# Gate and up products of an FFN as seven block products in place of eight

**Trace summary.** How to read it: one execution, slowest core, us unless ns; L and a number is a source line. 1 busy time by engine, 2 the same in 40 slices (tenths; PEclk the granted TensorE clock), 3 DMA queues, 4 the chain that set the end, 5 groups by cost and what they waited for, 6 DMA issues and landing times.

```text
span 1984.9 us, 33251 instructions
## 1 busy us (share of the span) xinstructions
PE 1869.2 (94%) x13447; PEld 1785.4 (90%) x13447; DVE 686.3 (35%) x885; ACT 620.3 (31%) x842; POOL 703.3 (35%) x366
## 2 busy tenths in 40 slices
PE   6898998988899999999899999999997999999997
PEld 5797888977799999999799999999995999999996
DVE  3626354454422222000544453455444222221002
ACT  3624233242422222112433243333324222222122
POOL 2433424242433333335422332232233433333343
PEclk9999999998999999999899999999997999999998
DMA  5112121211122222222231441343141222222321
GB/s 143 43 33 76 32 75 38 59 54 34 49 83 85 85 78 81 82 83 79 93 108 50 135 114 58 99 125 107 39 137 56 64 85 85 81 78 80 88 79 56
DMA packets 254283, 153.98 MB, mean 78 GB/s; under 512 B 5136, under 2 KB 245525, under 8 KB 254240
## 3 DMA queue, kind: packets, MB, share of 16 engines
q1 hardware_dynamic: 239582, 140.50, 24.8%
q10 hardware_dynamic: 14658, 12.89, 2.0%
HBM read 139.01 MB, written 14.36 MB: 77 GB/s over the span
## 4 chain that ended last, share of the span: by engine, by line
PE 83%; DVE 8%; issue 3%; ACT 3%; POOL 1%; DMA 1%; DVEq 0%; ACTq 0%; SPq 0%; POOLq 0%
PE acc L455 60%; PE acc L476 8%; PE mx L1462 8%; PE mx L834 5%; DVE t L778 1%; PE mx L519 1%; DVE n_xf L578 1%; DVE ca L1233 1%; PE mx L842 1%; DMA x_in<-in_x_sample 0%; DVE vs L1238 0%; ACT L527 0%; PE acc L1611 0%; POOL xn_lo L562 0%; POOL w_lo L448 0%
## 5 line engine op out<-in xcount | busy, mean ns | idle before, releaser
L448 POOL TENSOR_TENSOR w_lo<-raw,w_hi 128x1024 fp32r<-128x1024 f32 (+1 forms) x237 | 563.0, 2376 | 1123.2 <-ACT w_hi L442 1123.2
L455 PE MATMUL acc<-xn_hi,w_hi 128*128 128x288 f32 x2224 | 497.2, 305 | 1.7 <-ACT kb L707 1.3
L455 PE MATMUL acc<-xn_hi,w_lo 128*128 128x288 f32 x2224 | 476.6, 296 | 0.0
L455 PE MATMUL acc<-xn_lo,w_hi 128*128 128x288 f32 x2224 | 475.7, 295 | 0.0
L442 ACT ACTIVATE w_hi<-raw 128x1024 fp32r<-128x1024 f32 (+1 forms) x237 | 246.8, 1042 | 521.2 <-PE acc L455 474.1
L455 PEld LDWEIGHTS acc<-xn_hi,w_hi 128*128 128x128 f32 x2224 | 358.4, 190 | 17.4 <-issue 10.2
L455 PEld LDWEIGHTS acc<-xn_hi,w_lo 128*128 128x128 f32 x2224 | 358.1, 189 | 0.0
L455 PEld LDWEIGHTS acc<-xn_lo,w_hi 128*128 128x128 f32 x2224 | 358.0, 189 | 0.0
L592 DVE TENSOR_TENSOR x<-acc,x 128x576 f32<-128x576 f32 (+1 forms) x112 | 84.9, 758 | 348.8 <-PE acc L455 348.8
L684 DVE TENSOR_TENSOR f_h<-acc,f_g 128x576 f32<-128x576 f32 x44 | 33.4, 758 | 385.2 <-PE acc L455 385.2
L455 PE MATMUL acc<-h_hi,w_hi 128*128 128x288 f32 x704 | 150.8, 295 | 0.0
(11 more groups left out here) (326 smaller groups left out, 2284.5 us busy)
## 6 DMA issues: line engine op xcount, KB each, us to landing
raw<-in_odd_w_in SPq DMA_DIRECT2D x48, 512.0 KB, 5.0
raw<-in_ffn_w_gate SPq DMA_DIRECT2D x44, 512.0 KB, 3.7
raw<-in_ffn_w_up SPq DMA_DIRECT2D x44, 512.0 KB, 3.7
raw<-in_ffn_w_down SPq DMA_DIRECT2D x32, 512.0 KB, 3.7
raw<-in_even_w_in SPq DMA_DIRECT2D x29, 512.0 KB, 4.0
r_s<-in_state_ret SPq DMA_DIRECT2D x8, 1024.0 KB, 6.1
raw<-in_odd_w_out SPq DMA_DIRECT2D x16, 512.0 KB, 3.7
out<-r_s ACTq DMA_DIRECT2D x8, 1024.0 KB, 6.4
```

The lines of the kernel that those rows point to most:

```text
L448: nc.gpsimd.tensor_tensor(w_lo[:, d, 0:n * P], raw[:, s, 0:n * P], w_hi[:, d, 0:n * P].bitcast(F32), ALU.subtract).then_inc(w_ready, 1)
L455: ins = nc.tensor.matmul(out[:, h, :], w, mv[:, h * HALF:(h + 1) * HALF], start=first and n == 0, stop=last and n == 2)
```

**Starting point.**

| | us |
|---|---|
| median of 3 runs | 1988.57 (1984.76 to 1990.84) |
| the profiled execution | 1986.68 |
| its span, first to last instruction | 1984.9 |
| TensorE busy in the span | 1869.2 (94%) |
| VectorE, ScalarE, GpSimd busy | 686.3, 620.3, 703.3 |
| mean granted TensorE clock | 0.975 of 2.4 GHz |

**Reference program.**

```
for i in range(2):
    h = rmsnorm(x, norm_mix[i])
    x = x + (even_mixer(h) if i % 2 == 0 else odd_mixer(h))       # conv + gated DeltaNet / retention
    h = rmsnorm(x, norm_ffn[i])
    x = x + (silu(h @ ffn_w_gate[i]) * (h @ ffn_w_up[i])) @ ffn_w_down[i]
y = rmsnorm(x, final_norm)
```

**Change tried.** A gate tile and an up tile together are a 2 x 2 block matrix: rows are the upper and lower half of the input features (four k-tiles each, ONE and TWO), columns are gate and up. The tokens are a 2 x 2 block matrix too: the two halves of features by LEFT and RIGHT, the two halves of the columns. The product is formed as Winograd's variant of Strassen's algorithm: seven products of half size, of sums of weight blocks and sums of token blocks, and sums of the results. Tile 0 of each layer is still done plainly, units 0 to 20 (tiles 1 to 21) in the new form.

- Sums of weights: four subtractions or additions of 128 x 512 for each unit on VectorE, S1 to S4. Sums of tokens: four of 128 x 1152 once per layer, also VectorE; each is split in high (ScalarE) and low (VectorE).
- Splits per unit: high A (512 columns), B, C, D (1024 each) on ScalarE; low A on GpSimd, low B, C, D on VectorE, where before GpSimd did both low parts.
- TensorE per unit: P1, P4 and P3 of the unit before, P5, P6, P2, P7; 12 matmuls each. P4, P3, P6, P7 add to what a bank holds.
- Results: ScalarE copies PSUM partial results out (s after P1, m after P6, n after P7, 288 columns), VectorE adds them to others (c11, c12, c22), ScalarE takes Silu of c11 and c12, VectorE multiplies (h0, h1).
- h is kept whole in h_raw. Its first 9 tiles (EARLY) are split within the loop, one in two units (high ScalarE, low GpSimd), the other 13 after the loop (high ScalarE, low VectorE), and the down product waits for each of them in its first column.
- The norm before an FFN writes eight buffers n_xf8 in place of four, and its wait for a free one falls away. The first sums and the first A block are made ahead of the norm's end. Bank pair 1 is the first of the down product.

```diff
-    "up0": (FT // 2, (0, 1, 2, 3), (0, 1, 0, 1), (0, 1, 0, 1)),
-    "down0": (KT // 2, (0, 1, 2) * 2, (0, 1, 2) * 2, (0, 1)),
+    "up0": (1, (0, 1), (1, 2), (0, 1)),
+    "down0": (KT // 2, (0, 1, 2) * 2, (0, 1, 2) * 2, (1, 0)),
...
-                if not last and t >= 4:
+                if not last and t >= 4 and k % 2 == 0:
                     dve.wait_ge(q_lo[t % 2], (k * KT + t - 4) // 2 + 1)
...
+        def block_product(pe, out, whi, wlo, at, tokens, start):
+            mhi, mlo = tokens
+            for k in range(KH):
+                block = slice(at.start + k * P, at.start + (k + 1) * P)
+                for n, (w, mv) in enumerate(((whi, mhi), (whi, mlo), (wlo, mhi))):
+                    ins = nc.tensor.matmul(out, w[:, block], mv[:, k, :], start=start and k == 0 and n == 0,
+                                           stop=k == KH - 1 and n == 2, skip_group_check=not start)
...
         def ffn_tensor(pe, layer):
...
+            def P1(u, *names):
+                after(s_pool, u, "loA")
...
+            def P4_and_P3(u, names_4=("P4",), names_3=("P3",)):
+                a, f = banks_of(u)
+                after(s_dve, u, "loD")
+                after(s_act, u, "n")
+                pe.wait_ge(t_lo_ready, 4 * layer + 4)
+                s_pe.done(block_product(pe, a, *slot(SLOT_D), TWO, token_sum(4)[1:], False), *names_4)
+                after(s_dve, u, "c22")
+                s_pe.done(block_product(pe, f, *slot(SLOT_D), ONE, tokens(LOW, RIGHT), False), *names_3)
+
+            def P5_to_P7(u, names_5=("P5",)):
+                a, f = banks_of(u)
+                after(s_dve, u, "loB")
...
+                after(s_act, u, "s")
+                pe.wait_ge(t_lo_ready, 4 * layer + 2)
+                s_pe.done(block_product(pe, a, *slot(SLOT_B), TWO, token_sum(2)[1:], False), "P6")
+                after(s_dve, u, "loC")
+                if u is not first:
+                    after(s_dve, u.plus(-1), "c11")
+                s_pe.done(block_product(pe, P2_OUT, *slot(SLOT_C), TWO, tokens(LOW, LEFT), True), "P2")
+                after(s_act, u, "m")
...
+            unit(pe, up, 0, 0, wait_norm=k)
+            unit(pe, up, 0, 1)
+            emptied(pe, up, 0, 0)
+            P1(first, "P1")
+            P5_to_P7(first, ("P4", "P3", "P5"))
+            emptied(pe, up, 0, 1)
+            with pe.Fori(0, (UNITS - 1) // 2) as i:
+                for c in (1, 2):
+                    u = Unit(c, i)
+                    after(s_dve, u.plus(-2), "h0")
+                    P1(u, "P1")
+                    P4_and_P3(u.plus(-1))
+                    after(s_dve, u.plus(-2), "c12")
+                    P5_to_P7(u)
+            P4_and_P3(end, ("P1", "P4"), ("P3", "P5", "P6", "P2", "P7"))
...
+                            if t == 0 and k2 >= EARLY:
+                                pe.wait_ge(f_lo_vector, layer * (FT - EARLY) + k2 - EARLY + 1)
...
         def ffn_scalar(act, layer):
...
+            def period(u, ahead=True):
+                gate, other = tiles_of(u)
+                before = u.plus(-1)
+                copy_n(before, "n")
+                after(s_dve, u, "S3")
+                s_act.done(split(SLOT_C, gate), "hiC")
+                copy_s(u)
+                if ahead:
+                    hi_a(act, layer, u.plus(1), "hiA")
+                silu_0(before, *(("sg0",) if ahead else ("hiA", "sg0")))
+                after(s_dve, u, "S4")
+                after(s_pe, before, "P3")
+                s_act.done(split(SLOT_D, other), "hiD")
+                silu_1(before, "sg1")
+                copy_m(u, "m")
+                if ahead:
+                    hi_b(u.plus(1), "hiB")
...
             load_table(SILU)
+            hi_b(first, "sg0", "hiD", "sg1", "m", "hiB")
+            hi_of_sum(1)
+            hi_of_sum(3)
+            act.wait_ge(multiplied, plan.summed(up, 0, 0))
+            nc.scalar.activation(f_sg[:, :, :], pair_view(0), ACT.Silu).then_inc(drained[0], 1)
+            hi_of_sum(2)
+            act.wait_ge(multiplied, plan.summed(up, 0, 1))
+            after(s_dve, first, "S3")
+            s_act.done(split(SLOT_C, gate), "n", "hiC")
+            hi_of_sum(4)
+            copy_s(first)
+            hi_a(act, layer, first.plus(1), "hiA")
...
         def ffn_vector(dve, layer):
...
+            def period(u, ahead=True):
+                before, then = u.plus(-1), u.plus(1)
+                C_22(before, "c22")
+                lo_c(u, "loC")
+                if ahead:
+                    sums(then, "S1", "S1")
+                    sums(then, "S2", "S2")
+                H_0(before, *(("h0",) if ahead else ("S1", "S2", "h0")))
+                C_12(before, "c12")
+                if ahead:
+                    sums(then, "S3", "S3")
+                    sums(then, "S4", "S4")
+                lo_d(u, *(("loD",) if ahead else ("S3", "S4", "loD")))
+                H_1(before, "h1")
+                if ahead:
+                    lo_b(then, "loB")
+                C_11(u, *(("c11",) if ahead else ("loB", "c11")))
+
+            for n in SUM_ORDER[:3]:
+                add_tokens(n)
+            low_tokens(1)
+            lo_b(first, "loD", "h1", "loB")
+            low_tokens(2)
+            lo_c(first, "c11", "c22", "loC")
+            low_tokens(3)
+            dve.wait_ge(multiplied, plan.summed(up, 0, 1))
+            dve.wait_ge(drained[0], plan.drained(up, 0, 0) + 1)
+            nc.vector.tensor_tensor(halves(h_raw[:, 0, :]), pair_view(1), f_sg[:, :, :], ALU.mult)\
+                .then_inc(drained[1], 1)
+            add_tokens(4)
+            sums(first.plus(1), "S1", "S1")
...
         # GpSimd, in the loop: lo_a(unit 2 + 2i), lo_a(unit 3 + 2i), low part of h tile i
...
+                def load_pair(u):
+                    gate, other = tiles_of(u)
+                    col = u.i * (2 * P) + (u.c + 1) * P
+                    if u.c >= 2:
+                        s_dve.after(sp, layer, u.plus(-2), "loC")
+                    sp.dma_start(by_kt()(gate), wcol(wg, col)).then_inc(gate_in[u.par], 16)
+                    if u.c >= 2:
+                        s_dve.after(sp, layer, u.plus(-2), "loD")
+                    sp.dma_start(by_kt()(other), wcol(wu, col)).then_inc(up_in[u.par], 16)
```

More of the change, by code:

```diff
@@ L594, in ffn_tensor, with after @@
         def ffn_tensor(pe, layer):
             up, down, k = f"up{layer}", f"down{layer}", 2 * layer + 1
[L596 to L600, removed]
+            first, end = Unit(0), Unit(UNITS - 1)
+            def after(steps, u, name):
+                steps.after(pe, layer, u, name)
@@ L601, in ffn_tensor @@
+            P4_and_P3(end, ("P1", "P4"), ("P3", "P5", "P6", "P2", "P7"))
+            after(s_dve, end.plus(-1), "c12")
+            pe.wait_ge(f_lo_pool, (layer + 1) * EARLY)
             with pe.Fori(0, KT // 2) as i:
@@ L603, in ffn_tensor @@
                     p = plan.pair(down, t)
+                    if t == 1:
+                        after(s_dve, end, "c12")
                     pe.wait_ge(drained[p], plan.drained(down, i, t))
@@ new lines, in ffn_vector, with after, low, lo_b @@
+            first, end = Unit(0), Unit(UNITS - 1)
+            def after(steps, u, name):
+                steps.after(dve, layer, u, name)
+            def low(d, src, *names):
+                s_dve.done(nc.vector.tensor_tensor(w_lo[:, d, :], src, w_hi[:, d, :].bitcast(F32), ALU.subtract), *names)
+            def lo_b(u, *names):
+                after(s_act, u, "hiB")
+                low(SLOT_B, sigma[:, :], *names)
+            def lo_c(u, *names):
+                after(s_act, u, "hiC")
+                low(SLOT_C, tiles_of(u)[0], *names)
@@ new lines, in low_tokens, with C_22 @@
+            def low_tokens(n):
+                src, hi, lo = token_sum(n)
+                dve.wait_ge(t_hi_ready, 4 * layer + SUM_ORDER.index(n) + 1)
+                nc.vector.tensor_tensor(lo, src, hi.bitcast(F32), ALU.subtract).then_inc(t_lo_ready, 1)
+            def C_22(u, *names):
+                after(s_act, u, "n")
+                if u is not first:
+                    after(s_dve, u.plus(-1), "h1")
+                s_dve.done(nc.vector.tensor_tensor(C22, banks_of(u)[1], f_n[:, :], ALU.add), *names)
@@ new lines, in ffn_vector @@
+            add_tokens(4)
+            sums(first.plus(1), "S1", "S1")
+            sums(first.plus(1), "S2", "S2")
+            low_tokens(4)
+            sums(first.plus(1), "S3", "h0", "c12", "S3")
+            sums(first.plus(1), "S4", "S4")
+            lo_d(first, "loD")
+            lo_b(first.plus(1), "h1", "loB")
+            C_11(first, "c11")
+            with dve.Fori(0, EARLY) as i:
+                for c in (1, 2):
+                    period(Unit(c, i))
+            period(end.plus(-1))
@@ L691, in ffn_vector @@
+            period(end, ahead=False)
+            C_22(end, "c22")
+            H_0(end, "loC", "S1", "S2", "h0")
+            C_12(end, "c12")
+            for t in range(EARLY, EARLY + 2):
+                h_low(t)
```

(3 more changed lines are left out.)

299 lines of the change are left out of this document (253 added, 46 removed).

**Estimate beforehand.** TensorE's matmuls bound the gate/up stage. From the profiled 1986.68 us: -67.2, -0.4, +5.4 +4.4 idle, +0.3 handovers, +5.0 clock, +1.5 ends, +0.5 norm, -50.5 in all: 1936.2, median 1938; own range 1928 to 1950, 8 in 10 1922 to 1968.

**Outcome.** Run time went down by 3.1%.

The changed kernel takes 1926.28 us (median of 4 runs, 1924.49 to 1930.09) where the kernel before, on the same chip, takes 1987.57 (1984.76 to 1990.84): a ratio of 0.969, with an interval of 0.967 to 0.972, or 61.3 us less. The forecast was 1938, 50.5 us less. The profiled execution of the changed kernel is the slowest of its four, 1930.09 us with a span of 1928.3; some 4 us of that arose before the first FFN, in code that the change does not touch (the last addition to x ahead of layer 0's FFN starts at 506.83, before at 503.08). So I compare stretches and not ends.

What follows compares the result with a forecast made beforehand.

Steps and rivals of the forecast that it cites:

- the case without a hole at the start: Start of each layer: sum 4's high part does not hold copy s, so TensorE does not idle; 1923 us, chance 0.06.
- Seven products for eight: Gate/up loop: 84 matmuls a unit where 96 were, unit 12.8 to 11.2 us, 67.2 us less in all.
- VectorE's round holds: Gate/up loop: VectorE's twelve instructions, 8.7 us, fit the 11.2 us unit, with 0.45 us to spare plus another 0.5.
- the layout: Hand-made schedule of one gate/up unit over the engines; S1 waits for GpSimd until 4.2, VectorE closes its round 0.45 us early.
- The rival at 1990: Gate/up loop: VectorE's round takes 12.5 us and binds the unit, taking back 52 us; chance 0.05 wholly, 0.12 partly bound.
- Waits of TensorE's instruction stream: Rival, gate/up loop: some 14 waits a unit at 0.1 us each stay unhidden, 59 us, giving 1997; chance 0.04.
- the clock in the loop: Rival, gate/up loop: bank changes every 12 matmuls lower TensorE's clock in part, 54 us, giving 1992; chance 0.03.
- The hole at the start: Start of each layer: TensorE idles ahead of P6 for copy s, 5.4 us in layer 0, 4.4 in layer 1.
- The clock behind it: After each layer's starting idle time, TensorE runs slow for about 6 us, costing 2.5 us a layer, ends 0 to 3.
- The end of a layer: Last unit: P4 waits 0.75 us for copy n; the 13 late h tiles are ready before the down product wants them.
- The step that failed: Start of each layer: TensorE's path unchanged until the first plain unit ends, except 0.5 us added in layer 1's norm.

Runs made afterwards that it cites:

- sum 4 early: Changed kernel with VectorE's subtraction for token sum 4 moved directly behind the other three, ahead of the second plain tile: 1917.80 us, 0.964 of the kernel before.
- the changed kernel again: The changed kernel without any edit, run once more beside other kernels and the kernel before on one chip: 1925.27 us, 0.968.
- copy m first: On top of sum 4 early, ScalarE's copy m goes ahead of high D in each layer's first unit, with VectorE's order adapted: 1918.49 us, 0.965.

**Why the prediction was right, and where it missed.**

I take the stretch from the last addition to x ahead of an FFN to its first down matmul. Layer 0: 503.08 to 802.37 before and 506.83 to 779.08 after, 27.0 us less. Layer 1: 1519.88 to 1820.03 and 1496.52 to 1763.82, 32.9 less. What lies between and behind these stretches (down products, the heads of layer 1, the last norm) is as long as before within 0.4 us. So the two FFN starts and loops hold 59.9 us of the change, against 50.5 forecast. 1926 us lies below the 1928 to 1950 that the prediction called its own range, and inside the wider 1922 to 1968. Its lower end was put there for the case without a hole at the start; the hole was there, and the time came so low for other reasons, nearly half of the missing 10.8 us by a step that failed (below). That it stayed in the range is in this part luck.

- **Seven products for eight, 67.2 us.** Right, and the unit is 11.13 us where 11.2 was written. The pitch fell from 133.3 to 132.5 ns, 0.07 us in 40 units, another 2.8 us. That a block in one half of the tokens could run closer than halves in turn was not in the prediction.
- **VectorE's round holds.** Right, and with about 1.7 us to spare where the layout gave 0.95. The single steps had their estimated lengths. But the layout put them end to end, where the trace has them 0.5 us a period closer, and it let S1 wait 1.25 us for GpSimd, where the trace has S2 0.97 longer. The rival at 1990 was further off than it looked: one more instruction of 1.2 us a unit costs nothing, two cost 27 us.
- **Waits of TensorE's instruction stream, the clock in the loop.** Both rivals are out: TensorE is busy for all of 210 and 215 us at clock 1.00. The Trainium skill ("TensorE: Matmul & The Clock Gate", section "A second HAM failure mode: psum-queue depth-cycling") tells of a kernel in which TensorE often idles for a short time between groups of matmuls as it cycles through banks, and whose clock swings. This loop does not meet that: its blocks of 12 change banks, but in 210 and 215 us no idle time stands between them.
- **The hole at the start.** Right in place, cause and size: 4.98 and 4.21 us lost for 5.4 and 4.4, on copy s behind the high part of sum 4. Making sum 4 early takes the hole away.
- **The clock behind it.** 2.5 us a layer were taken. In 6 us behind layer 0's hole 26 matmuls pass at clock 0.52, where the loop passes 45: 19 x 0.1325 = 2.5 us. In 4 us behind layer 1's, 21 where 30 would: 1.2. So 3.7 for 5.0. The share of a layer is not fixed: in the changed kernel again, with holes of the same 4.8 and 4.0 us, 4 us behind layer 0's (541.36 to 545.36) hold 18 matmuls at 0.57, and 6 us behind layer 1's (1525.60 to 1531.60) hold 26 at 0.53, which costs 1.6 and 2.5 us.
- **The end of a layer.** 0.75 us each were forecast and 0.76 is lost; no wait for a low part of h is in the trace.
- **The step that failed.** The prediction said that "until the end of the first plain unit nothing on TensorE's path moves" and added 0.5 us for layer 1's norm. But the phases of gate and up went from eleven rounds of a loop to one, and the planner takes the smaller of two distances for the first split only where a phase has more than one round. So the wait of the first split fell from seven to four groups of the last output projection. That is worth 4.6 us in layer 1 (9.31 to 4.71), shown from both sides: 5.6 us gained in the kernel before, some 8 (with 4 of uncertainty) lost in the changed one. In layer 0 it moves the norm by 0.25 us (7.76 to 7.51): there TensorE's sum for the norm waits 1.5 us for VectorE's copies to out_rows. The 0.5 us charged were 0.3: in layer 1 VectorE's weight sums end at 1503.11, ahead of the first normed tile, and the first matmul comes 3.47 us behind the logarithm, 3.17 before. The diff had the line; I read it as bookkeeping.

Summed up: forecast 50.5, plus 2.8 (pitch), plus 4.6 and 0.25 (norms of layers 1 and 0), plus 0.2 (weight sums ahead of the norm, 0.3 for 0.5), plus 0.6 (holes, 9.2 for 9.8) and 1.3 (clock) is 60.25; the ends are as forecast. The stretches say 59.9, the medians 61.3. The 0.35 us against the stretches have no row of their own.

**What to carry to other kernels.**

When a change alters the number of rounds of a loop or the shape of a phase, read again every wait that is computed from it, also for work ahead of the stage that the change is about. Where several engines hand a short list of results to each other in program order, write the queue of each from its first item and ask of every item what stands behind it: one subtraction moved six places ahead was worth 7 to 8 us here. And measure the slack of an engine that a layout calls nearly full by adding work to it.

**What the runs showed of the hardware that was not expected.**

The matmuls of 288 columns in halves that alternate come every 133.3 ns, and with 24 of one half in a row every 132.5 (144 in 19.08 us), with nothing else changed (gate/up loop of the kernel before). In the down products the same turn gave 133.3 to 132.6 (140.81 and 140.01 us by 1056).

Behind an idle time of TensorE of 2.08 us, at the start of layer 1 with sum 4 early, the granted clock of the stretch 1525 to 1535 was 0.84 in the mean; with copy m first, with two idle times of 1.0 and 1.4 us at the same place, it stayed at 1.00 in the same stretch. That is one execution of each, and the two traces of the changed kernel show that the loss behind a hole of the same length differs (2.5 and 1.6 us behind 4.8, 1.2 and 2.5 behind 4.0). The lost clock of a hole is part of what its removal brings: with sum 4 early, 5.9 us less idle came out as 7.75 in the two stretches.
